# Four row units tile by tile, and the next h turned inside the last unit

### What does this kernel compute?

```python
# first block; the second is built alike, with another mixer
for l in range(DEPTH):
    mod = (c_act @ w_ada[l] + b_ada[l]).reshape(B, N_MOD, D_MODEL)
    h = modulate(rms_norm(x, norm_gain[l, 0]), mod[:, 0], mod[:, 1])
    x = x + 0.5 * mod[:, 2][:, None, :] * swiglu(h, ffn_w_gate[l, 0], ffn_w_up[l, 0], ffn_w_down[l, 0])
    h = modulate(rms_norm(x, norm_gain[l, 1]), mod[:, 3], mod[:, 4])
    x = x + mod[:, 5][:, None, :] * hybrid_mixer(h, ...)     # ends with merged @ w_out
    h = modulate(rms_norm(x, norm_gain[l, 2]), mod[:, 6], mod[:, 7])
    x = x + 0.5 * mod[:, 8][:, None, :] * swiglu(h, ffn_w_gate[l, 1], ffn_w_up[l, 1], ffn_w_down[l, 1])
```

### What was edited?

The last four row units of an f stage go token tile by token tile, the turns of the last hidden block lie between them, and the high and low halves of the next stage's first two units are made in that stage's `begin`, when the four slots come free. PE turns the next stage's first tile between the two halves of the last row unit, in the mixers too. VectorE's `begin` has another order. In an f stage the last two `ada` products move from units 27 and 30 to 24 and 28; the units at which the sums are made (`HALVES_AT`) stay.

```diff
--- before.py
+++ after.py
@@ -99,7 +99,7 @@
              "a": ((4, 5), (8, 10), (12, 14), (16, 18), (20, 22), (24, 26)),
              "b": ((4, 6), (9, 11), (15, 17), (27, 29), (31, 33), (35, 37))}
 
-ADA_AT = {"f": {7: 0, 12: 1, 17: 2, 22: 3, 27: 4, 30: 5},
+ADA_AT = {"f": {7: 0, 12: 1, 17: 2, 22: 3, 24: 4, 28: 5},
           "a": {4: 0, 8: 1, 12: 2, 16: 3, 19: 4, 29: 5},
           "b": {5: 0, 9: 1, 15: 2, 28: 3, 32: 4, 36: 5}}
 
@@ -514,6 +514,9 @@
 
             def begin(s):
                 norm(s, 0)
+                if s:
+                    high(s, 0)
+                    high(s, 1)
                 for half in range(2):
                     high_of_h(s, 0, half)
                 high(s, 2)
@@ -560,12 +563,11 @@
                             silu(n, 0)
                             silu(n, 1)
                         high(s, k + 4)
-                    for k in range(UP[n], DOWN[n - 1] + PARTS[n - 1]):
-                        if n == LAST and k == DOWN[n - 1]:
-                            high_of_hidden(n, 0)
-                            high_of_hidden(n, 1)
+                    for k in range(UP[n], DOWN[n - 1] + (PARTS[n - 1] if n < LAST else 0)):
                         high(s, k + 4)
                         modulate(s, k)
+                high_of_hidden(LAST, 0)
+                high_of_hidden(LAST, 1)
 
             def evacuate(s, j, tt, table, dst, func=ACT.Copy):
 
@@ -633,8 +635,6 @@
                 high(s, first_out + 3)
                 for half in range(2):
                     high_of_h(s, 1, half, 4)
-                high(s, first_out + 4)
-                high(s, first_out + 5)
 
             def mixer_a(s):
                 l = (s // 3) % 2
@@ -794,8 +794,6 @@
                 high(s, WO_B + 3)
                 for half in range(2):
                     high_of_h(s, 1, half, 4)
-                high(s, WO_B + 4)
-                high(s, WO_B + 5)
 
             act.dma_start(x[:, :, :], t["x"].rearrange("b (t p) n -> p (b t) n", p=P)).then_inc(x_landed.sem, 16)
             act.dma_start(scale_all[:, :], t["gains"][0, :].partition_broadcast(P)).then_inc(gain_landed.sem, 16)
@@ -942,12 +940,15 @@
                     update(s - 1, 0, 0)
                     update(s - 1, 0, 1)
                 norm(s, 0)
-                if s:
-                    update(s - 1, 1, 0)
+                if 0 < s < 12:
+                    low(s, 0)
                 if s < 12:
                     low_of_h(s, 0, 0)
                     low_of_h(s, 0, 1)
+                if 0 < s < 12:
+                    low(s, 1)
                 if s:
+                    update(s - 1, 1, 0)
                     update(s - 1, 1, 1)
                 if s < 12:
                     low(s, 2)
@@ -983,7 +984,7 @@
                 low(s, 6)
                 low(s, 7)
                 for n in range(1, LAST + 1):
-                    for k in range(GATE[n], DOWN[n - 1] + PARTS[n - 1]):
+                    for k in range(GATE[n], DOWN[n - 1] + (PARTS[n - 1] if n < LAST else 0)):
                         if k == GATE[n]:
                             if n > 1:
                                 low_of_hidden(n - 1, 0)
@@ -991,11 +992,10 @@
                         if k == DOWN[n - 1] - 1:
                             product(n, 0)
                             product(n, 1)
-                        if n == LAST and k == DOWN[n - 1]:
-                            low_of_hidden(n, 0)
-                            low_of_hidden(n, 1)
                         low(s, k + 4)
                         scale_ready(s, k)
+                low_of_hidden(LAST, 0)
+                low_of_hidden(LAST, 1)
 
             def attention(s, gates_from, log_sums):
                 kind = STAGES[s]
@@ -1153,8 +1153,6 @@
                 low(s, WO_A + 3)
                 for half in range(2):
                     low_of_h(s, 1, half, 4)
-                low(s, WO_A + 4)
-                low(s, WO_A + 5)
 
             def mixer_b(s):
                 l = (s // 3) % 2
@@ -1217,8 +1215,6 @@
                 low(s, WO_B + 3)
                 for half in range(2):
                     low_of_h(s, 1, half, 4)
-                low(s, WO_B + 4)
-                low(s, WO_B + 5)
 
             def first_sum(p, n):
                 dve.wait_ge(first_landed[p].sem, 16)
@@ -1297,10 +1293,10 @@
                                       h_high[:, tile, :], h_low[:, tile, :], tile == 0 and i == 0)
                 last.then_inc(used.sem, 1)
 
-            def row_unit(s, k, tt, src, tiles, start=False, last=False, taken_before=None):
+            def row_unit(s, k, tt, src, tiles, start=False, last=False, taken_before=None, halves=(0, 1)):
 
                 wh, wl = weights(s, k, 2)
-                for half in range(2):
+                for half in halves:
                     if taken_before is not None:
                         pe.wait_ge(acc_taken.sem, acc_taken.at(s, taken_before + 2 * tt + half + 1))
                     c = slice(512 * half, 512 * half + 512)
@@ -1309,8 +1305,14 @@
                                      wh[:, kk, c], wl[:, kk, c], start and kk == 0)
                     if last and (tt, half) != (1, 1):
                         ins.then_inc(acc_done.sem, 1)
-                if tt == 1:
+                if tt == 1 and 1 in halves:
                     ins.then_inc(used.sem, 1)
+
+            def turn_next(s):
+
+                if s < 11:
+                    for half in range(2):
+                        turn_h(s + 1, 0, half)
 
             def turn_h(s, tt, half, merged=0):
                 pe.wait_ge(normed.sem, normed.at(s, merged + 2 * tt + half + 1))
@@ -1355,12 +1357,12 @@
                         last = nc.tensor.transpose(bank[2 + tt][:, P * j:P * j + P], src[:, P * j:P * j + P], ident)
                     last.then_inc(hidden_turned.sem, 1)
 
-                def down(n, part, tt):
+                def down(n, part, tt, halves=(0, 1)):
                     if part == 0:
                         pe.wait_ge(hidden_split.sem, hidden_split.at(s, 2 * n + tt + 1))
                     first = 4 * (n % 2) + 2 * part
                     row_unit(s, DOWN[n] + part, tt, y, (first, first + 1), start=n == 0 and part == 0,
-                             last=n == LAST and part == PARTS[n] - 1)
+                             last=n == LAST and part == PARTS[n] - 1, halves=halves)
 
                 gate(0, 0, 0)
                 gate(0, 0, 1)
@@ -1383,19 +1385,26 @@
                         up(n, 0, part)
                         up(n, 1, part)
                         ada(s, UP[n] + part)
+                    if n == LAST:
+                        break
                     for part in range(PARTS[n - 1]):
                         for tt in range(TT):
                             down(n - 1, part, tt)
                         ada(s, DOWN[n - 1] + part)
-                        if n == LAST and part == 0:
-                            turn_hidden(n, 0)
-                            turn_hidden(n, 1)
-                    if n < LAST:
-                        turn_hidden(n, 0)
-                        turn_hidden(n, 1)
-                for tt in range(TT):
-                    for part in range(PARTS[LAST]):
-                        down(LAST, part, tt)
+                    turn_hidden(n, 0)
+                    turn_hidden(n, 1)
+                down(LAST - 1, 0, 0)
+                turn_hidden(LAST, 0)
+                down(LAST - 1, 1, 0)
+                turn_hidden(LAST, 1)
+                down(LAST, 0, 0)
+                down(LAST, 1, 0)
+                down(LAST - 1, 0, 1)
+                down(LAST - 1, 1, 1)
+                down(LAST, 0, 1)
+                down(LAST, 1, 1, (0,))
+                turn_next(s)
+                down(LAST, 1, 1, (1,))
 
             def attention(s, gate_unit, log_sums):
                 kind = STAGES[s]
@@ -1479,8 +1488,11 @@
                                 turn_h(s, 1, half, 4)
                         if i % 2 == 0:
                             pe.wait_ge(h_ready.sem, h_ready.at(s, 4 + 2 * tt + i // 2 + 1))
-                        row_unit(s, first + i, tt, h, (2 * i, 2 * i + 1), start=i == 0, last=i == 3,
-                                 taken_before=(8 if STAGES[s] == "a" else 4) if i == 0 else None)
+                        for half in range(2):
+                            row_unit(s, first + i, tt, h, (2 * i, 2 * i + 1), start=i == 0, last=i == 3,
+                                     taken_before=(8 if STAGES[s] == "a" else 4) if i == 0 else None, halves=(half,))
+                            if (tt, i, half) == (1, 3, 0):
+                                turn_next(s)
 
             def mixer_a(s):
                 def block(j, part, tt, fresh=False):
@@ -1656,9 +1668,9 @@
                            skip_group_check=True)
                 mm(bank[p][:, :], ones[0:1, :], first_bias[p // 2][:, 512 * (p % 2):512 * (p % 2) + 512], start=False, stop=True,
```

(4 more changed lines are left out.)

### What does the profiler show before the change?

One profiled execution on the slowest core, in us unless ns is written; L12 is line 12 of the kernel. 1 busy time (PEld: TensorE's weight loads), 2 busy tenths in 40 slices (PEclk: granted clock), 3 DMA queues, 4 the chain that ended last, 5 costly groups with the idle time before them and its releaser, 6 DMA issues.

```text
span 2955.9 us, 34090 instructions
## 1 busy us (share of the span) xinstructions
PE 2807.4 (95%) x14027; PEld 2322.7 (79%) x14027; DVE 1952.5 (66%) x2186; ACT 1276.6 (43%) x1403; POOL 0.8 (0%) x6
## 2 busy tenths in 40 slices
PE   5999999899999999899999999998999999999898
PEld 3887877787787877688788799877878879987787
DVE  4667856666666767666676767557676666756654
ACT  2444545434443545444444434444444344344443
POOL 0000000000000000000000000000000000000000
PEclk9999989999999989999999999999999999999999
DMA  7786743477677763367577677526767758663562
GB/s 256 273 298 215 267 147 112 163 268 249 216 277 258 256 228 116 120 235 248 193 271 248 216 261 236 181 84 219 256 213 249 262 184 287 216 210 102 189 209 94
DMA packets 324706, 634.22 MB, mean 215 GB/s; under 512 B 12482, under 2 KB 92546, under 8 KB 324552
## 3 DMA queue, kind: packets, MB, share of 16 engines
q1 hardware_dynamic: 311616, 619.73, 60.2%
q10 hardware_dynamic: 12936, 12.31, 1.4%
HBM read 630.89 MB, written 8.97 MB: 216 GB/s over the span
## 4 chain that ended last, share of the span: by engine, by line
PE 80%; DVE 13%; issue 4%; ACT 3%; DMA 0%; DVEq 0%; ACTq 0%; SPq 0%
PE bank L1266 17%; PE bank L1267 17%; PE bank L1268 17%; PE acc L1266 7%; PE acc L1268 7%; PE acc L1267 7%; DVE ada_sum L881 3%; DVE w_both L859 2%; PE acc L1415 2%; PE bank L1450 2%; ACT w_both L478 1%; PE bank L1332 1%; PE bank L1355 1%; DVE x L910 1%; DVE work L908 1%
## 5 line engine op out<-in xcount | busy, mean ns | idle before, releaser
L859 DVE TENSOR_TENSOR w_both<-raw,w_both 128x2048 fp32r<-128x2048 f32 x432 | 986.1, 2288 | 519.6 <-ACT w_both L478 518.7
L478 ACT ACTIVATE w_both<-raw 128x2048 fp32r<-128x2048 f32 x432 | 825.6, 1913 | 850.4 <-PE bank L1268 419.7
L1266 PE MATMUL bank<-w_both,h 128*128 128x512 f32 (+1 forms) x2176 | 852.5, 392 | 36.0 <-DVE h L936 25.5
L1267 PE MATMUL bank<-w_both,h 128*128 128x512 f32 (+1 forms) x2176 | 831.0, 382 | 0.0
L1268 PE MATMUL bank<-w_both,h 128*128 128x512 f32 (+1 forms) x2176 | 830.9, 382 | 0.0
L1266 PEld LDWEIGHTS bank<-w_both,h 128*128 128x128 f32 x2176 | 416.7, 191 | 125.3 <-issue 40.3
L1268 PEld LDWEIGHTS bank<-w_both,h 128*128 128x128 f32 x2176 | 416.0, 191 | 79.4
L1267 PEld LDWEIGHTS bank<-w_both,h 128*128 128x128 f32 x2176 | 416.8, 192 | 77.6 <-issue 4.1
L881 DVE SCALAR_TENSOR_TENSOR ada_sum<-raw,c_act,ada_sum 128x512 f32<-128x512 f32 x476 | 357.5, 751 | 14.3
L1266 PE MATMUL acc<-w_both,y 128*128 128x512 f32 x896 | 361.2, 403 | 4.0 <-DVE y L1008 4.0
L1268 PE MATMUL acc<-w_both,y 128*128 128x512 f32 x896 | 350.7, 391 | 0.0
(11 more groups left out here) (157 smaller groups left out, 2090.6 us busy)
## 6 DMA issues: line engine op xcount, KB each, us to landing
raw<-in_w_ada_all SPq DMA_DIRECT2D x136, 1024.0 KB, 5.0
raw<-in_w_in SPq DMA_DIRECT2D x128, 1024.0 KB, 5.7
raw<-in_ffn_gate_all SPq DMA_DIRECT2D x88, 1024.0 KB, 5.6
raw<-in_ffn_up_all SPq DMA_DIRECT2D x88, 1024.0 KB, 5.3
raw<-in_ffn_down_all SPq DMA_DIRECT2D x88, 1024.0 KB, 5.0
raw<-in_w_branch SPq DMA_DIRECT2D x12, 1024.0 KB, 7.1
raw<-in_w_out SPq DMA_DIRECT2D x8, 1024.0 KB, 5.0
raw<-in_w_conv_out SPq DMA_DIRECT2D x8, 1024.0 KB, 5.0
```

The lines of the kernel that those rows point to most:

```text
L478: activate(w_high[:, n % SLOTS, :], src, ACT.Copy).then_inc(high_ready.sem, 1)
L859: tensor(w_low[:, n % SLOTS, :], raw_of("unit", s, k, 0)[0], w_high[:, n % SLOTS, :].bitcast(F32), ALU.subtract).then_inc(low_ready.sem, 1)
L1266: mm(dst, a_h, b_h, start=start, stop=False, skip_group_check=True)
L1267: mm(dst, a_h, b_l, start=False, stop=False, skip_group_check=True)
```

### What were the times without the change?

| what | value |
|---|---|
| profiled execution | 2957.7 us, span 2955.9 us |
| mean granted clock of PE | 0.975 |
| PE busy | 2807.4 us, 95% |
| PEld busy | 2322.7 us, 79% |
| DVE busy | 1952.5 us, 66% |
| ACT busy | 1276.6 us, 43% |
| DMA | 634.22 MB, mean 215 GB/s |

### Faster or slower?

New time over old: 1.0058, so slower.

The changed kernel takes 2971.87 us (median of seven runs, 2963.36 to 2982.15), the kernel before 2956.22 us (seven runs, 2952.58 to 2958.13): ratio 1.0058, 95% interval 1.0039 to 1.0077. It is slower by 0.6%, where faster was forecast. The profiled execution of the changed kernel is the fastest of the seven, with a span of 2961.6 us beside 2955.9 us before.

The account below looks back on a forecast made before the run. PE was taken to bound the kernel, the change acting at its idle stretches. Terms: -24 - 3 + 26 - 7 = -8, with small gains -11 us, giving 2946 us, range 2926 to 2966 (faster 0.54, same 0.22, slower 0.24).

Parts of the forecast that it names:

- The modulation products: Products moved to units 24 and 28 precede their sums; PE waits 1.8 us at each in seven stages: +26 us.
- The low clock behind these waits and behind the turn of the next h: Slower case, chance 0.24: waits at units 24, 28 and behind the turn bring low clock, 2 us in twelve stages, about 2970.
- The mixers: At the stage boundary after each mixer, about 6 us gained, four times: -24 us.
- The feed-forward boundaries: At the end of feed-forward stages: about 4 us lost again as third and fourth unit wait, so a boundary gains nothing.
- VectorE's queue: At the stage boundary, first update to fourth low half: 20.0 us grows to 26.2 us, against 21.8 us of PE work.
- hidden waits: PE's waits for the hidden block end because the sums come sooner: -7.0 us in all.
- small gains: At the feed-forward boundaries, unspecified gains that take the sum from -8 to -11 us.
- The tail: At the end of the last stage: its tail starts about 2.7 us sooner, entered as -3 us.

### Why was the prediction wrong?

The forecast was 2946 us, a gain of 11 us; the kernel took 2971.87 us against 2956.22 us. The main cause: the last two modulation products of each feed-forward stage were moved to units 24 and 28, ahead of sums that end about 2 us later. With the sums in time, and all else of the change kept (only the product ahead of these and the place of one scale shift as well), the kernel took 2926.45 us in place of 2971.09 us, 44.6 us less.

- **The modulation products: the step that failed, by its size.** They were priced at 1.8 us of waiting each in seven stages, 26 us, and apart from that 7.0 us of PE's waits for a hidden block were to end, as the sums before them come sooner. The waits were right: 28.2 us in 14 waits, and the 7.0 us went. But the term measured 44.6 us, not 26. Left out of the sum were the matmuls at the lower clock level that stand behind ten of the 14 waits. Around two such products PE issued 15 and 13 instructions in 6 us at a granted clock of 0.72; about 27 fit without a wait, and 24 and 23 were issued in a stage where waits of the same 1.98 us were not followed by the lower level. Between a second execution of the changed kernel and the version with the sums in time PE's busy time falls from 2811.2 to 2790.9 us, 20.3 us, beside 29.8 us of waits; other waits give back some of it. With the move of the products alone, in the kernel before, the time was 2994.25 us against 2956.95 us: 37.3 us, and 44.3 us with the 7.0 us that ended there too. The low clock behind these waits and behind the turn of the next h had been named as what would make it slower, at 2970 us, and counted as the unlikely case. At the products it came; behind the turn it cost little, as the mixers below show. That 2970 us lies so near the measured time is partly luck: it adds 24 us in twelve stages, where the runs show 18.6 us more at the products of seven and a gain 5.4 us smaller than forecast at the ends of the feed-forward stages.
- **The mixers: right.** A gain of 6 us at each of four boundaries, 24 us, was forecast. With the mixers' ends changed alone the kernel took 2934.02 us, 22.9 us less. Behind a mixer PE had issued 25 instructions in 13 us at a clock of 0.71; behind the changed one it issued 49 at 0.91.
- **The feed-forward boundaries: right in kind, the gain smaller.** VectorE's queue was forecast to take 26.2 us from the first update to the fourth low half, and to give back what the early turn saves; it takes 26.0 us, and 28.8 us of waits for low halves stand where waits for tokens and h had been. Between the mixers alone and the version with the sums in time lie 7.6 us (2934.02 to 2926.45), which all of the feed-forward tails share, the hidden waits among them; 7.0 us of hidden waits, 3 us of tail and 3 us of small gains had been forecast, these last with no row behind them and though a boundary was said to gain nothing. The hidden waits went, but waits for low halves grew from 14.0 to 33.8 us between these two. The size of the 7.6 us is not sure: the intervals of the two ratios overlap (0.9901 to 0.9936 and 0.9886 to 0.9919).
- **The tail: right in kind, smaller.** 2.7 us were forecast for the end of the last stage. From the end of PE's last matmul to the end of the span it was 8.5 us before (2947.4 to 2955.9) and is 7.3 us after (2954.3 to 2961.6), 1.2 us less.

So the sum by runs is -22.9 for the mixers, -7.6 for the feed-forward tails, and +44.6 for late sums: +14.1 us, the difference between 2971.09 and 2956.95 us measured side by side. It holds by construction, as its terms are differences of the same medians; the move of the products alone (37.3 + 7.0 us) is what bears out the 44.6 apart from it.

The clock's two levels are seen in the spacing of matmul starts: 0.43 us behind the wait, 0.23 us once it is over. By the Trainium skill, page "TensorE: Matmul & The Clock Gate", part "The HAM clock gate", back-to-back matmuls of 512 columns start every 426.7 ns at the lower level and every 215.7 ns at the upper. The figure for the lower level agrees with this trace; that for the upper is some 11 ns below it, as 24 starts in a row (539.75 to 545.19 us) lie 0.227 us apart here.

### What carries over to other kernels?

When an operation moves earlier in an in-order queue, what it waits for must move earlier by as much: compare the end of the last input with the end of the work just ahead, and follow the chain behind the move as well (here the scale that the next gate product waits for), or the wait only changes its place. Price a wait of PE at its idle time and at the slow matmuls behind it: here 29.8 us of waits went together with 20.3 us of busy time. A mixed change should be split before it is judged, as a gain of about 30 us (2926.45 us against 2956.50 us of the kernel before) was hidden here under late sums that cost 44.6.

### What did the hardware show?

The changed kernel has 14 waits of PE for sums in its feed-forward stages, of 1.98 us or a little more (2.4 us at most). Ten of them were followed by the lower clock level, with a granted clock of 0.72 in a window of 6 us; four of 1.98 to 2.03 us were not (1.00). In a second execution it was ten again, but not the same ten. A wait of 1.8 us at a stage start was likewise followed by the lower level in one execution and not in the other (0.89 and 1.00 behind the same mixer). The changed kernel spread over 18.8 us in its first seven runs, the kernel before over 5.6 us; later, side by side, it was 5.2 us in five runs and 11.0 us in ten, so it is not shown that such waits widen the spread.
